# Experts with high and low token parts in one stationary block

### What does this kernel compute?

```python
def hierarchical_moe(h, wg_r, bg_r, we_r, be_r, w_gate, w_up, w_down):
    ...
    order = jnp.argsort(eid)
    ...
    def expert_block(args):
        tok, e = args
        xb = h_pad[tok]
        hid = jax.nn.silu(xb @ w_gate[e]) * (xb @ w_up[e])
        return hid @ w_down[e]
    ...
    y = jnp.zeros((n + 1, d_), h.dtype).at[buf_tok].add(out)[:n]
```

### Which lines change?

The stationary block `st_both` holds the 64 high parts in its first 64 columns and the 64 low parts in the others. Two products for each of 8 row blocks (against `whi` and `wlo`) give both halves; lo x lo is now in the sum too. ScalarE copies the results of gate and up (128x512) to `gu_sb`, and four products of `gu_sb` with `fold`, two identities of 64 stacked, add the halves and turn them at once. ScalarE applies SiLU to the turned gate, VectorE multiplies and makes `hT_hi` and `hT_lo`, now 64 columns wide, and ScalarE alone copies out the result of the down product.

```diff
-    st_hi = at("st_hi", o_a, [P, 2, KT, P], F32R)
-    st_lo = at("st_lo", o_a + 8 * KB, [P, 2, KT, P], F32R)
+    st_both = at("st_both", o_a, [P, 2, KT, P], F32R)
+    fold = at("fold", o_a + 8 * KB, [P, blk])
     y_sb = at("y_sb", o_a + 16 * KB, [P, 4, D])
-    g_sb = at("g_sb", o_w, [P, 2, DE])
-    hid = at("hid", o_w + 2 * KB, [P, 2, DE])
-    hT_hi = at("hT_hi", o_w + 4 * KB, [P, 2, 2, P], F32R)
-    hT_lo = at("hT_lo", o_w + 6 * KB, [P, 2, 2, P], F32R)
+    gu_sb = at("gu_sb", o_w, [P, 2, 2 * DE])
+    sg = at("sg", o_w + 4 * KB, [P, 2, 2 * blk])
+    hid = at("hid", o_w + 5 * KB, [P, 2, 2 * blk])
+    hT_hi = at("hT_hi", o_w + 6 * KB, [P, 2, 2, blk], F32R)
+    hT_lo = at("hT_lo", o_w + 7 * KB, [P, 2, 2, blk], F32R)
+    assert 2 * blk == P
...
         def pool_part(pool, st):
-            nc.gpsimd.memset(st_hi[:, :, :, blk:P].bitcast(F32), 0.0)
-            nc.gpsimd.memset(st_lo[:, :, :, blk:P].bitcast(F32), 0.0).then_inc(s_z, 1)
             def body(a):
                 if a.had(2):
                     pool.wait_ge(pe_unit, a.e * 3 + (u0 - 5) if not a.first or a.e > 2 else u0 + 2)
                 b = a.p % 2
                 n = pool.value_load(start_i[0:1, bass.ds(a.e, 1)], min_val=0, max_val=SLOTS)
                 src = sorted_h[:, :, bass.ds(n, blk)]
-                nc.gpsimd.tensor_copy(st_hi[:, b, :, 0:blk], src).then_inc(s_cp, 1)
+                nc.gpsimd.tensor_copy(st_both[:, b, :, 0:blk], src).then_inc(s_cp, 1)
                 pool.wait_ge(s_cp, a.e + 1)
                 pass_wait(pool, "pool")
-                nc.gpsimd.tensor_tensor(st_lo[:, b, :, 0:blk], src, st_hi[:, b, :, 0:blk].bitcast(F32), ALU.subtract).then_inc(s_stat, 1)
+                nc.gpsimd.tensor_tensor(st_both[:, b, :, blk:P], src, st_both[:, b, :, 0:blk].bitcast(F32), ALU.subtract).then_inc(s_stat, 1)
             each(pool, body)
-        def turn(pe, e, b, had_one):
-            pe.wait_ge(s_hid, e + 1)
-            if had_one:
-                pe.wait_ge(s_hl, e)
-            for j in range(2):
-                i = nc.tensor.transpose(PS[:, 2, j * P:(j + 1) * P], hid[:, b, j * P:(j + 1) * P], ident)
-            i.then_inc(s_tr, 1)
+        def folded(b):
+            return PS[:, 7 if b else 2, 0:4 * blk]
+        def add_halves(pe, e, b, had_two):
+            pe.wait_ge(s_gu, e + 1)
+            if had_two:
+                pe.wait_ge(s_hid, e - 1)
+            for k in range(4):
+                i = nc.tensor.matmul(folded(b)[:, k * blk:(k + 1) * blk], gu_sb[:, b, k * P:(k + 1) * P], fold[:, :], start=True, stop=True)
+            i.then_inc(s_fold, 1)
         def down(pe, e, b, s, u, had_two):
             pe.wait_ge(lo_ready, u + 1)
             pe.wait_ge(s_hl, e + 1)
             if had_two:
                 pe.wait_ge(s_ya, e - 1)
-                pe.wait_ge(s_yd, e - 1)
             h, l = (w.rearrange("p (j n) -> p j n", j=2) for w in parts(s, True))
             for half in range(2):
                 c = slice(half * 512, (half + 1) * 512)
                 for j in range(2):
                     for k, (x_, w_) in enumerate(((hT_hi, h), (hT_hi, l), (hT_lo, h))):
-                        i = nc.tensor.matmul(PS[:, 3 + 2 * b + half, :], x_[:, b, j, :], w_[:, j, c],
+                        i = nc.tensor.matmul(PS[0:blk, 3 + 2 * b + half, :], x_[:, b, j, :], w_[:, j, c],
                                              start=(j == 0 and k == 0), stop=(j == 1 and k == 2))
             i.then_inc(pe_unit, 1)
         def pe_part(pe):
-            pe.wait_ge(s_z, 1)
             def product(a, k):
                 s, u, _ = a.unit(k)
                 b = a.p % 2
                 pe.wait_ge(lo_ready, u + 1)
                 h, l = (w.rearrange("p (c n) -> p c n", c=KT) for w in parts(s, True))
                 for c in range(KT):
-                    for m, (x_, w_) in enumerate(((st_hi, h), (st_hi, l), (st_lo, h))):
-                        i = nc.tensor.matmul(PS[:, b, k * DE:(k + 1) * DE], x_[:, b, c, :], w_[:, c, :],
-                                             start=(c == 0 and m == 0), stop=(c == KT - 1 and m == 2))
+                    for m, w_ in enumerate((h, l)):
+                        i = nc.tensor.matmul(PS[:, b, k * DE:(k + 1) * DE], st_both[:, b, c, :], w_[:, c, :],
+                                             start=(c == 0 and m == 0), stop=(c == KT - 1 and m == 1))
                 i.then_inc(pe_unit, 1)
             def body(a):
                 pe.wait_ge(s_stat, a.e + 1)
                 if a.had(2):
-                    pe.wait_ge(s_hid, a.e - 1)
+                    pe.wait_ge(s_gu, a.e - 1)
                 product(a, 0)
                 if a.had(1):
-                    turn(pe, a.e - 1, (a.p - 1) % 2, a.had(2))
+                    add_halves(pe, a.e - 1, (a.p - 1) % 2, a.had(3))
                 product(a, 1)
                 if a.had(1):
                     s, u, _ = a.unit(2)
                     down(pe, a.e - 1, (a.p - 1) % 2, s, u, a.had(3))
+            pe.wait_ge(s_i2, 1)
             each(pe, body)
-            turn(pe, NE - 1, 1, True)
+            add_halves(pe, NE - 1, 1, True)
             s, u, _ = last.unit(2)
             down(pe, NE - 1, 1, s, u, True)
-        def act_hid(act, a):
+        def y_out(act, a):
+            b, slot = (a.p - 1) % 2, (a.p - 1) % 4
+            act.wait_ge(pe_unit, a.unit(2)[1] + 1)
+            if a.had(5):
+                act.wait_ge(y_store[slot], (a.q - (1 if a.p == 0 else 0)) * 16)
+            nc.scalar.activation(y_sb[0:blk, slot, :].rearrange("p (h n) -> p h n", h=2), PS[0:blk, 3 + 2 * b:5 + 2 * b, :], ACT.Copy).then_inc(s_ya, 1)
+        def act_silu(act, a):
             b = (a.p - 1) % 2
-            act.wait_ge(s_tr, a.e)
+            act.wait_ge(s_fold, a.e)
             if a.had(3):
-                act.wait_ge(pe_unit, a.e * 3 + (u0 - 4))
-            nc.scalar.activation(hT_hi[:, b, :, :].rearrange("p j n -> p (j n)"), PS[:, 2, 0:DE], ACT.Copy).then_inc(s_hh, 1)
-        def y_out(eng, a, half, s_y):
-            b, slot = (a.p - 1) % 2, (a.p - 1) % 4
-            eng.wait_ge(pe_unit, a.unit(2)[1] + 1)
-            if a.had(5):
-                eng.wait_ge(y_store[slot], (a.q - (1 if a.p == 0 else 0)) * 16)
-            c = slice(half * 512, (half + 1) * 512)
-            src, dst = PS[0:blk, 3 + 2 * b + half, :], y_sb[0:blk, slot, c]
-            (nc.scalar.activation(dst, src, ACT.Copy) if half == 0 else nc.vector.tensor_copy(dst, src)).then_inc(s_y, 1)
+                act.wait_ge(s_hid, a.e - 2)
+            nc.scalar.activation(sg[:, b, :], folded(b)[:, 0:2 * blk], ACT.Silu).then_inc(s_silu, 1)
         def act_part(act, st):
             def body(a):
                 if a.had(1):
-                    act_hid(act, a)
+                    act_silu(act, a)
                 split_hi(act, *a.ahead(0), wide=True)
                 act.wait_ge(pe_unit, a.unit(1)[1] + 1)
                 if a.had(2):
-                    act.wait_ge(s_hid, a.e - 1)
-                b = a.p % 2
-                nc.scalar.activation(g_sb[:, b, :], PS[:, b, 0:DE], ACT.Silu).then_inc(s_silu, 1)
+                    act.wait_ge(s_fold, a.e - 1)
+                nc.scalar.activation(gu_sb[:, a.p % 2, :], PS[:, a.p % 2, :], ACT.Copy).then_inc(s_gu, 1)
                 split_hi(act, *a.ahead(1), wide=True)
                 if a.had(1):
                     split_hi(act, *a.ahead(2), wide=True)
-                    y_out(act, a, 0, s_ya)
+                    y_out(act, a)
             split_hi(act, u0 + SPLIT, u0 + SPLIT, (u0 + SPLIT) // RAW + 1, wide=True)
             each(act, body)
-            act_hid(act, last)
-            y_out(act, last, 0, s_ya)
+            act_silu(act, last)
+            y_out(act, last)
         def dve_hid(dve, a):
             b = (a.p - 1) % 2
+            dve.wait_ge(s_silu, a.e)
+            nc.vector.tensor_tensor(hid[:, b, :], sg[:, b, :], folded(b)[:, 2 * blk:4 * blk], ALU.mult).then_inc(s_hid, 1)
+            if a.had(3):
+                dve.wait_ge(pe_unit, a.e * 3 + (u0 - 4))
+            dve.wait_ge(s_hid, a.e)
+            nc.vector.tensor_copy(hT_hi[:, b, :, :].rearrange("p j n -> p (j n)"), hid[:, b, :]).then_inc(s_hh, 1)
             dve.wait_ge(s_hh, a.e)
-            nc.vector.tensor_tensor(hT_lo[:, b, :, :].rearrange("p j n -> p (j n)"), PS[:, 2, 0:DE],
+            nc.vector.tensor_tensor(hT_lo[:, b, :, :].rearrange("p j n -> p (j n)"), hid[:, b, :],
                                     hT_hi[:, b, :, :].rearrange("p j n -> p (j n)").bitcast(F32), ALU.subtract).then_inc(s_hl, 1)
         def dve_part(dve, st):
...
                 if a.had(1):
                     dve_hid(dve, a)
                 split_lo(dve, *a.ahead(0)[:2], wide=True)
-                dve.wait_ge(s_silu, a.e + 1)
-                dve.wait_ge(pe_unit, a.unit(1)[1] + 1)
-                if a.had(2):
-                    dve.wait_ge(s_tr, a.e - 1)
-                b = a.p % 2
```

(10 more changed lines are left out.)

### What did one profiled run look like?

The page is one execution under the profiler, slowest core; times in us unless marked ns, Lnnn a source line. Parts: engine busy times, 40 slices in busy tenths (PEclk is TensorE's granted clock), DMA queues, the critical chain, the costliest instruction groups (busy, mean ns, idle before and its releaser), DMA issues.

```text
span 2921.4 us, 39326 instructions
## 1 busy us (share of the span) xinstructions
PE 2515.8 (86%) x15640; PEld 2248.1 (77%) x15640; DVE 1473.0 (50%) x1608; ACT 1094.6 (37%) x1148; POOL 383.0 (13%) x205
## 2 busy tenths in 40 slices
PE   5789666777499999999399759999998998899996
PEld 5667656667489999989289648888897987798896
DVE  2345466643479999999411272243322544333333
ACT  2453421232167777777222322212223541222221
POOL 0000022200145555544100000000000000000000
PEclk9899888889699999999699789999998999899998
DMA  5102100001079999999422102233322001222320
GB/s 202 58 2 72 44 1 1 1 1 62 0 267 378 377 370 376 380 371 370 157 87 87 58 0 73 90 98 101 98 90 87 1 1 58 68 92 91 97 87 37
DMA packets 166972, 357.21 MB, mean 122 GB/s; under 512 B 6496, under 2 KB 127456, under 8 KB 150336
## 3 DMA queue, kind: packets, MB, share of 16 engines
q1 hardware_dynamic: 165264, 346.63, 33.3%
q0 software_dynamic: 1584, 8.78, 0.8%
HBM read 336.52 MB, written 18.87 MB: 122 GB/s over the span
## 4 chain that ended last, share of the span: by engine, by line
PE 78%; DVE 10%; ACT 4%; DMA 4%; issue 2%; DVEq 1%; ACTq 1%; POOL 0%; SPq 0%; POOLq 0%; PEldq 0%
PE PS L321 33%; PE PS L2148 12%; PE PS L1405 9%; PE PS L877 5%; PE PS L1391 5%; DMA raw<-in_w_down 2%; PE PS L358 2%; DVE wlo L249 1%; PE PS L1983 1%; PE PS L1986 1%; PE PS L1249 1%; PE PS L1995 1%; ACT whi L242 1%; DVEq L2223 1%; PE PS L508 1%
## 5 line engine op out<-in xcount | busy, mean ns | idle before, releaser
L249 DVE TENSOR_TENSOR wlo<-raw,whi 128x2048 fp32r<-128x2048 f32 x246 | 590.3, 2401 | 589.7 <-ACT whi L242 589.2
L242 ACT ACTIVATE whi<-raw 128x2048 fp32r<-128x2048 f32 x246 | 470.3, 1912 | 486.6 <-PE PS L321 271.5
L321 PE MATMUL PS<-act_hi,whi 128*128 128x512 f32 x736 | 286.9, 390 | 3.2 <-DVEq L2223 3.2
L321 PE MATMUL PS<-act_lo,whi 128*128 128x512 f32 x736 | 286.7, 389 | 0.0
L321 PE MATMUL PS<-act_hi,wlo 128*128 128x512 f32 x736 | 286.7, 389 | 0.0
L321 PE MATMUL PS<-whi,act_hi 128*128 128x256 f32 x896 | 256.5, 286 | 15.8 <-DVEq L2223 15.8
L321 PE MATMUL PS<-wlo,act_hi 128*128 128x256 f32 x896 | 256.3, 286 | 0.0
L321 PE MATMUL PS<-whi,act_lo 128*128 128x256 f32 x896 | 256.1, 286 | 0.0
L1369 POOL TENSOR_TENSOR st_lo<-sorted_h,st_hi 128x512 fp32r<-128x512 f32 x64 | 186.6, 2915 | 11.6 <-POOL st_hi L1366 11.6
L321 PEld LDWEIGHTS PS<-whi,act_hi 128*128 128x128 f32 x896 | 174.6, 195 | 16.9 <-issue 14.5
L321 PEld LDWEIGHTS PS<-whi,act_lo 128*128 128x128 f32 x896 | 174.6, 195 | 0.0
(11 more groups left out here) (494 smaller groups left out, 5704.4 us busy)
## 6 DMA issues: line engine op xcount, KB each, us to landing
raw<-in_w_up SPq DMA_DIRECT2D x80, 1024.0 KB, 6.6
raw<-in_w_down SPq DMA_DIRECT2D x80, 1024.0 KB, 7.1
raw<-in_w_in SPq DMA_DIRECT2D x66, 1024.0 KB, 5.1
raw<-in_w_gate SPq DMA_DIRECT2D x64, 1024.0 KB, 7.2
y_sorted<-y_sb SPq DMA_DIRECT2D x64, 256.0 KB, 6.4
raw<-in_w_out SPq DMA_DIRECT2D x8, 1024.0 KB, 5.0
raw<-in_w_ml SPq DMA_DIRECT2D x4, 1024.0 KB, 5.3
raw<-in_w_sc SPq DMA_DIRECT2D x4, 1024.0 KB, 5.1
```

The costliest lines, as they stand in the source:

```text
L242: nc.scalar.activation(parts(u, wide)[0], raw[:, raw_slot(u), :], ACT.Copy).then_inc(hi_ready, 1)
L249: nc.vector.tensor_tensor(lo, raw[:, raw_slot(u), :], hi.bitcast(F32), ALU.subtract).then_inc(lo_ready, 1)
L321: last = nc.tensor.matmul(ps[:, m, :], a, b, start=(c == 0 and k == 0), stop=(c == KT - 1 and k == 2))
```

### What were the times without the change?

| what | value |
|---|---|
| time, median of 3 runs | 2917.0 us (2916.61 to 2924.27) |
| the profiled execution: its time, its span | 2923.21 us, 2921.4 us |
| TensorE busy | 2515.8 us (86%) |
| VectorE busy | 1473.0 us (50%) |
| ScalarE busy | 1094.6 us (37%) |
| GpSimd busy | 383.0 us (13%) |
| TensorE on the chain that ended last | 78% of the span |
| of the chain, gate and up products (L1405) and down products (L1391) | 9% and 5% |
| DMA, mean over the span | 122 GB/s, 357.21 MB |

### Faster or slower?

The kernel needs nearly the same time, 0.24% more.

The changed kernel took 2928.93 us (median of 42 runs, 2915.09 to 2993.25), the kernel before in the same sessions 2921.92 us. The ratio is 1.0024 with a 95% interval of 1.0015 to 1.0033: 0.24% slower, about 7 us. Forecast were 2911 us and a range of 2898 to 2920 us.

What follows compares the result with a forecast made beforehand. The prediction took weight and store transfers, 9.09 us an expert, to bound the expert stage. About 3 us gained in the steady stretch and 3 us at the start gave 2917 - 6 = 2911 us, range 2898 to 2920.

Steps and rivals of the forecast that it cites:

- VectorE, at most about 8.2 us of work, stays below the period and costs nothing: Expert stage: VectorE loses the 674 ns output copy, gains one short operation, and stays below 9.09 us an expert.
- Transfers fill the period: Expert stage: 3.41 MB an expert at 375 GB/s take 9.09 us, so TensorE's saving there mostly becomes idle time.
- A gain of 3 us in the steady stretch: Steady part of the expert stage: about 3 us gained from the one per cent when queues were not full.
- A gain of 3 us at the start: Start of the expert stage: a third fewer first products hold the first loads back less, giving about 3 us.
- TensorE falls to about 7.1 us: Expert stage: 16 of 48 gate and up products go, leaving TensorE about 7.1 us of work an expert.
- The clock as the way to a slower end: Expert stage: gaps cost TensorE its full clock; at 0.75 an expert takes 9.5 us, kernel about 2940; slower overall 0.09.
- within 0.3% of the kernel before: Whole kernel: the outcome band given the highest chance, 0.57, against 0.34 for faster and 0.09 for slower.

### Why was the prediction wrong?

**The main cause.** The changed kernel is 0.24% slower because delays of VectorE's splits, which stand still while GpSimd works, now lengthen an expert's period; before the change TensorE's own work covered them. Two experiments bound it. With GpSimd's work cut to an eighth and all else as changed, the kernel took 2914.3 us and its ratio to the kernel before fell from 1.0024 to 0.9985, about 11 us; the same cut in the kernel before gave 0.08%, about 2 us. With GpSimd's work cut in both, the change is worth 0.07%, which is within the noise. There was next to nothing to win, because under the old period of 9.05 us an expert lay two other limits: the weight transfers (a period of 8.93 us with GpSimd's work cut) and VectorE with GpSimd in its way (8.86 us with half of every load). An expert's three splits rose from 7.28 to 7.63 us and its period to 9.23 us.

**VectorE, at most about 8.2 us of work, stays below the period and costs nothing: this step failed.** The prediction compared each engine's busy time with the 9.09 us of the transfers and let all that is saved turn into idle time. The busy time itself came out near the forecast: VectorE was busy 474 of 530 us, 8.26 us of the 9.23. But a part of every split record is time in which it stands still for GpSimd, how much depends on when GpSimd starts, and a split that ends late now holds back TensorE: it waited 50 of 530 us for splits, and for none in the kernel before. With half the loads, so that transfers did not bind, VectorE was busy 481 of 500 us and the period was still 8.86. The hint stood in the trace before: the same subtraction on the same shape had a mean of 2273 ns for one buffer and 2501 ns for the others.

The Trainium skill, page "SBUF — State Buffer", section "Who interferes with whom", says that VectorE and GpSimd share a port pair under an exclusive lock, that a VectorE instruction with two SBUF inputs contends with a GpSimd instruction that reads SBUF, and one with at most one SBUF input outside the two-port modes does not. The trace agrees for the split, which has two SBUF inputs: begun 0.15 us after GpSimd's subtraction, it took 3.39 us for 2.28 and ended 2.15 us after GpSimd did. By that rule the change also moved work to the contending side, as `hT_lo` was made from PSUM and one SBUF input before and from two SBUF inputs now. The runs bound that part: `hT_lo` took 317 ns in the changed kernel and 301 ns with GpSimd's work cut.

**Transfers fill the period: right for the kernel before, not for the changed one.** The prediction said that 3.41 MB an expert at 375 GB/s already take 9.09 us, and that most of TensorE's saving would turn into idle time. TensorE's busy time in 530 us fell from 521 to 454 us with no gain. But 375 GB/s was not the most that the queue can do: with GpSimd out of the way it moved 382 GB/s, busy 99.8%, and the period was 8.93 us. In the changed kernel the queue was busy 97.5% for 98.7% before.

**A gain of 3 us in the steady stretch: wrong in sign.** The queues were to fill up the last per cent. Their rate fell instead, from 376 to 369 GB/s, and 0.18 us an expert make a loss of about 11 us.

**A gain of 3 us at the start: right in kind, about half in size.** The seventh load issued from 812 us on came 25.6 us after the first product before and 23.9 us after the change, 1.7 us sooner. Two of the first splits took 3.35 and 3.32 us on the chain, again beside GpSimd.

**TensorE falls to about 7.1 us: mis-sized.** The four products that add the halves and turn them were taken at the 0.22 us of the two transposes; they took 0.84 us. TensorE was busy 454 of 530 us, 7.90 us an expert. With half the loads and GpSimd's work cut, where the clock stayed at 1.00, it was 7.65 us.

**The clock as the way to a slower end: it moved, but was not the cause.** The granted clock was 0.98 in the steady stretch for 1.00 before (the forecast's slower end put it at 0.75), that is, part of the time at 1.2 GHz in place of 2.4. Each of its six drops there came shortly after a gap of about 2 us in TensorE's work. With six idle products ahead of the down product the clock stayed at 1.00, and the kernel took 2927.98 us beside 2927.35.

**Luck.** The time stayed within 0.3% of the kernel before, which the prediction held most likely, but not for its reason: a forecast gain of 6 us was in fact a loss in the steady stretch, less a small gain at the start.

**What stays open.** How the splits' 0.35 us become 0.18 us of the period is not shown. With 12 products added to TensorE's work of each expert, the splits were as long (7.66 us) and the period was 9.10, of which TensorE's work fills 9.01. One reading is that delays cost more when loads are released unevenly through four buffers, because the queue then runs short at times. The releases did become less even: the time from one load of up weights to the next scattered by 1.03 us (standard deviation) for 0.23 before. But the queue was not left without a load: two or more were under way, from issue to landing, in 99.5% of the stretch for 96.4% before. Why its share fell to 97.5% was only argued.

### What carries over to other kernels?

Before work is taken off the busiest engine, ask how far below it the next limits lie; here two of them lay within 0.2 us of a 9.05 us period, and no saving above that could show. Add VectorE and GpSimd up together where both read SBUF: here three undisturbed splits (6.9 us) and GpSimd's copy and subtraction (0.61 and 1.39 us in one expert of the changed kernel) make 8.9 us, an estimate close to the period of 8.86 us with half the loads. Look for one instruction on one shape with two different means in the trace: the difference is waiting, and its size changes with the schedule. An engine that sets the pace can also hide what the collisions of others cost.

### What did the runs show of the hardware?

One core's transfers between HBM and SBUF held 382 GB/s over 500 us, stores of 256 KB an expert included, with the queue busy 99.8%. Of two subtractions that both read SBUF, one on VectorE and one on GpSimd, the later one stood still for the other: 3.39 us for 2.28. Four float32 products of a 128x128 stationary block with 64 columns took 0.84 us, nearly four times the 0.22 us of two 128x128 transposes.
